# A fused GLA and stick-breaking block on 8 cores: parameters in one early load, the key norm applied to finished scores, and another order of the small steps

### What does this kernel compute?

```
h = rmsnorm(x, g_mix);  z = h @ w_in            # 11 groups of columns
log_a = log_sigmoid(lr @ w_alpha + b_alpha) / 16
# branch A, per head (4 heads, dk 128), chunks of 64, b = cumsum(log_a) in a chunk
past = (q*exp(b)) @ (k*exp(-b)).T;  future = (q*exp(-b)) @ (k*exp(b)).T
attn = where(causal, past, future)              # inside a chunk
o = attn @ v + (q*exp(b)) @ state               # earlier chunks through the state
y_a = (rmsnorm(o) * silu(gate_a)) @ w_out_gla
# branch B, per head (8 heads): stick-breaking, strictly causal
z = q @ k.T * scale
w = exp(log_sigmoid(z) + sum over s<j<t of log_sigmoid(-z_j))
y_b = ((w @ v) * silu(gate_b)) @ w_out_sb
x = x + (sigmoid(m_a)*y_a + sigmoid(m_b)*y_b) @ w_out
x = x + sigmoid(rmsnorm(x) @ w_ple_gate) * (p @ w_ple);  out = rmsnorm(x)
```

### Which lines change?

Four parts.

1. *One early load.* `gains` and `w_lr` become one input `front_in` (128x144, 72 KB), loaded first in ScalarE's queue into `front_raw`. VectorE copies the 16 gains out of it (`gains`), and ScalarE and VectorE wait for that; GpSimd splits the low-rank weights from it. The load of `alpha` (162 KB) moves from SP's queue to ScalarE's, in second place. The load of ka0 goes behind the second x slice, not the first, and its HIGH and LOW parts go behind the second slice too; TensorE does head 0's key products of slices 0 and 1 together.
2. *Norm on finished scores.* `scale_keys` goes. Heads 0 and 1: ScalarE copies the keys to ke128 (`take_keys`). Heads 2 and 3: VectorE multiplies the decays with the keys in PSUM, and frees the bank with the second product. `take_off` copies with the row's 1/rms as its scale, and waits for `block_rstd`. The diagonal parts of all heads get it in one product on VectorE behind the last `take_diag`, and `high_scores` waits for that.
3. *Order of the heads' steps.* ScalarE makes the own forms' decays ahead of enb and eb. VectorE does the own forms and the spanned queries ahead of the decayed keys (but for head 0), and the query pieces' HIGH and LOW parts are moved. TensorE's first diagonal step waits for the decayed keys, the first off step for ke128.
4. *Order in the score loop of branch B.* ScalarE: Abs, Relu, then Exp of the group before and the WT copies, then Exp and Ln. VectorE: the WT rests and the gb and hn LOW parts stand between the product with norm and the scan.

The core of the diff:

```diff
+    front_raw = place("front_raw", [P, 2 * KD + KD * RANK], R1 + 54)
@@ SP
                 sy.dma_start(xt[k][:, :], x_t[k * P:(k + 1) * P, :]).then_inc(x_in[k], 16)
-                if k == 0:
+                if k == 1:
                     load(0)
...
-            sy.dma_start(walp_raw[:, :], alpha).then_inc(alpha_in, 16)
@@ TensorE
                     if n == 0:
-                        pe.wait_ge(gla_done, gla_at(h, "qlate"))
+                        pe.wait_ge(gla_done, gla_at(h, "qlate" if h == 0 else "kd" if h >= 2 else "ki"))
+                        is_taken(pe, ("k", h))
...
-                        pe.wait_ge(gla_done, gla_at(h, "far_1"))
+                        pe.wait_ge(gla_done, gla_at(h, "far_1" if h == 0 else "ke128"))
...
-                for half in range(2):
-                    mm = key_products(0, half, k)
+                for i in ((), (0, 1), (2,), (3,), (4,), (5,), (6,), (7,))[k]:
+                    for half in range(2):
+                        mm = key_products(0, half, i)
@@ ScalarE
-            act.dma_start(gain[:, :], gains[:, 0:KD]).then_inc(gains_in, 16)
-            act.dma_start(wlr_raw[:, :, :].rearrange("p k r -> p (k r)"), w_lr).then_inc(wlr_in, 16)
-            act.dma_start(ple_gain[:, :], gains[:, KD:2 * KD]).then_inc(gains_in, 16)
+            act.dma_start(front_raw[:, :], front_in).then_inc(front_params_in, 16)
+            act.dma_start(walp_raw[:, :], alpha).then_inc(alpha_in, 16)
...
+            def take_keys(h):
+                is_full(act, ("k", h))
+                frees(copy(ke128[h][:, :], at(("k", h))[:, :]), ("k", h))
...
                 ins = copy(dst[:, :, h * OWN:(h + 1) * OWN],
-                               at(("off", h))[:, c0:c0 + OWN * n].rearrange("p (g t) -> p g t", t=OWN))
+                               at(("off", h))[:, c0:c0 + OWN * n].rearrange("p (g t) -> p g t", t=OWN),
+                               small[:, RS + j:RS + j + 1])
...
-            gate_logs(1)
+            take_keys(1)
             is_full(act, "qaT")
             frees(copy(qaT[:, :], at("qaT")[:, :]), "qaT")
+            gate_logs(1)
...
             high_parts("qb", 2)
+            high_parts("qb", 3)
             gate_logs(3)
+            high_parts("qb", 4)
             take_off(1)
-            high_parts("qb", 3)
+            high_parts("qb", 6)
             decays(3)
-            high_parts("qb", KD - 1)
...
+            take_queries(0)
+            high_parts("qb", KD - 1)
+            high_parts("ga", 0)
+            take_queries(1)
             take_off(GH - 2)
-            take_queries(0)
-            high_parts("ga", 1)
-            take_queries(1)
@@ VectorE
-                frees(v.tensor_tensor(ke128[h % 2][:, :], at(("k", h))[:, :], norm[:, :], ALU.mult), ("k", h))
...
+                        k_ = at(("k", h))[:, :]
+                        done_(v.tensor_tensor(enb[i][:, :], k_, enb[i][:, :], ALU.mult))
+                        frees(v.tensor_tensor(eb[i][:, :], k_, eb[i][:, :], ALU.mult), ("k", h))
...
+                own_decayed()
+                queries_later()
+                if h < GH - 1:
+                    low_pieces("qb", h - 1)
+                keys_decayed()
+                if h == GH - 1:
+                    low_pieces("qb", KD - 1)
+                keys_to_end()
...
                 sums(h)
+                if h == GH - 1:
+                    low_pieces("qb", 6)
                 gla_head(h)
...
+            v.tensor_tensor(diag, diag, small[:, RS:RS + NB].rearrange("p (j o) -> p j o", o=1).to_broadcast(
+                [P, NB, GW]), ALU.mult).then_inc(diag_part, 1)
```

More of the change, by code:

```diff
@@ L226, in hybrid_block @@
     epsc = place("epsc", [P, 1], R3 + 24.5)
-    gain = place("gain", [P, KD], R3 + 24.53125)
-    ple_gain = place("ple_gain", [P, KD], R3 + 24.5625)
+    gains = place("gains", [P, 2 * KD], R3 + 24.53125)
+    gain, ple_gain = gains[:, 0:KD], gains[:, KD:2 * KD]
+    front_raw = place("front_raw", [P, 2 * KD + KD * RANK], R1 + 54)
     RAW_AT = [R4 + 4 * i for i in range(RAWS)] + [
@@ L243, in hybrid_block @@
     ssum = place("ssum", [P, T], R1 + 48)
-    wlr_raw = place("wlr_raw", [P, KD, RANK], R1 + 52)
     wlr = place("wlr", [P, KD, 2, RANK], R1 + 52.5, F32R)
@@ L486, in gla_at @@
         def gla_at(h, step):
-            return len(GLA_STEPS) * h + GLA_STEPS.index(step) + 1
+            return sum(len(s) for s in GLA_STEPS[:h]) + GLA_STEPS[h].index(step) + 1
         RMS_ORDER = [[ROW_OWN], ["gla"], ["u"], ["out"]]
@@ L1171, in decays @@
                              scale=1.0 / TAU).then_inc(gate_done, 1)
+                s.activation(enb[i][:, :], Y[i][:, :], ACT.Exp, scale=1.0 / TAU).then_inc(gate_done, 1)
+                s.activation(eb[i][:, :], Y[i][:, :], ACT.Exp, scale=-1.0 / TAU).then_inc(gate_done, 1)
             def take_off(h):
@@ L1638, in _ @@
                     low_slice(0)
+                if i < NB:
+                    dve.wait_ge(z_relu, i + 1)
+                    dve.wait_ge(z_ln, i + 1)
+                    v.tensor_tensor_scan(y[:, ::-1], a[:, ::-1], y[:, ::-1], 0.0, ALU.add, ALU.add).then_inc(cum, 1)
+                    dve.wait_ge(cum, i + 1)
+                    frees(v.tensor_tensor(y, z, y, ALU.subtract), ("z", g))
                 if i == NB - 1:
@@ L1792 @@
     shared = {
-        "x": rows(x[0]), "x_t": rows(x[0].T), "gains": np.concatenate([by_partition(g_mix[0]), by_partition(g_ple[0])], 1),
-        "w_in": rows(w_in[0]), "w_lr": by_partition(w_in[0][:, lr:lr + rank]), "wk_t": rows(w_in[0][:, kb:kb + d].T),
+        "x": rows(x[0]), "x_t": rows(x[0].T), "w_in": rows(w_in[0]),
+        "front_in": np.concatenate([by_partition(a) for a in (g_mix[0], g_ple[0], w_in[0][:, lr:lr + rank])], 1),
+        "wk_t": rows(w_in[0][:, kb:kb + d].T),
         "alpha": alpha_rows(w_alpha[0], b_alpha[0]), "g_gla_out": rows(g_gla_out[0]),
@@ L1798 @@
     }
-    order = ["consts", "x", "x_own", "p_own", "x_t", "x_own_t"] + [n for n in shared if n not in ("x", "x_t")]
+    order = ["consts", "x", "x_own", "p_own", "x_t", "x_own_t", "front_in"] + [
+        n for n in shared if n not in ("x", "x_t", "front_in")]
     maps = []
```

160 lines of the change are left out of this document (84 added, 76 removed).

### Where does the old version spend its time?

How to read it: one execution, slowest core, us unless ns; L and a number is a source line. 1 busy time by engine, 2 the same in 40 slices (tenths; PEclk the granted TensorE clock), 3 DMA queues, 4 the chain that set the end, 5 groups by cost and what they waited for, 6 DMA issues and landing times.

```text
span 454.9 us, 6341 instructions; the slowest of 8 cores (444.3 to 454.9 us)
## 1 busy us (share of the span) xinstructions
PE 397.3 (87%) x2146; PEld 340.9 (75%) x2146; DVE 258.2 (57%) x377; ACT 233.7 (51%) x356; POOL 25.6 (6%) x19
## 2 busy tenths in 40 slices
PE   0799999948869999998689999999999999786982
PEld 0467878837768987897578998998999997664772
DVE  0898956975230660465646546441313467886984
ACT  1998757752040660456637527332225369556774
POOL 1030030000000001000100011021011000000000
PEclk9999999985585999999969999999999999999997
DMA  7993450460022785001200557354128599999501
GB/s 198 316 270 97 92 140 0 104 175 0 1 92 91 237 276 184 0 1 48 93 0 6 179 234 282 101 232 138 47 93 324 169 307 336 308 281 320 175 0 48
DMA packets 35945, 68.19 MB, mean 150 GB/s; under 512 B 2425, under 2 KB 15353, under 8 KB 35914
## 3 DMA queue, kind: packets, MB, share of 16 engines
q1 hardware_dynamic: 35194, 67.46, 46.8%
q10 hardware_dynamic: 720, 0.34, 0.3%
HBM read 67.27 MB, written 0.52 MB: 149 GB/s over the span
## 4 chain that ended last, share of the span: by engine, by line
PE 67%; ACT 11%; DVE 10%; issue 7%; DMA 3%; ACTq 1%; DVEq 0%; SPq 0%
PE psT L930 12%; PE psC L664 7%; PE psT L941 7%; PE psB L687 6%; PE psB L742 5%; DVE LOW L594 4%; PE psA L742 4%; ACT HIGH L1048 4%; PE psA L900 3%; PE psB L951 3%; PE psC L862 3%; PE psA L962 3%; PE psT L723 2%; DMA ple_gain<-in_gains 2%; PE psT L785 2%
## 5 line engine op out<-in xcount | busy, mean ns | idle before, releaser
L594 DVE TENSOR_TENSOR LOW<-RAW,HIGH 128x1024 fp32r<-128x1024 f32 x74 | 87.5, 1218 | 23.7 <-ACT HIGH L1048 23.7
L1048 ACT ACTIVATE HIGH<-RAW 128x1024 fp32r<-128x1024 f32 x74 | 74.5, 1055 | 10.0 <-DMA RAW<-in_w_in 6.0
L930 PE MATMUL psT<-WT,hnh 128*128 128x512 f32 (+1 forms) x192 | 50.0, 347 | 0.0
L930 PEld LDWEIGHTS psT<-WT,hnh 128*128 128x128 f32 x192 | 34.0, 188 | 4.5
L1428 DVE TENSOR_TENSOR ahl<-psT,ahh 128x512 fp32r<-128x512 f32 x8 | 5.5, 692 | 50.0 <-ACT ahh L1048 50.0
L930 PE MATMUL psT<-WT,hnl 128*128 128x512 f32 (+1 forms) x96 | 33.3, 347 | 0.0
L628 POOL TENSOR_TENSOR hnf<-hnf,small 128x1024 f32<-128x1024 f32 x8 | 16.4, 2046 | 269.8 <-DMA hnf<-in_x 269.8
L900 PE MATMUL psA<-HT,QP 128*128 128x512 f32 (+1 forms) x144 | 30.1, 364 | 0.9 <-DVE QP L1428 0.9
L664 PE MATMUL psC<-HIGH,hTo 128*128 128x512 f32 x96 | 29.7, 409 | 0.5 <-DVE LOW L594 0.5
L900 PEld LDWEIGHTS psA<-HT,QP 128*128 128x128 f32 x144 | 24.6, 196 | 5.1 <-issue 1.3
L900 PE MATMUL psB<-HT,QP 128*128 128x384 f32 (+2 forms) x144 | 25.5, 330 | 0.0
(11 more groups left out here) (226 smaller groups left out, 913.6 us busy)
## 6 DMA issues: line engine op xcount, KB each, us to landing
RAW<-in_w_in SPq DMA_DIRECT2D x64, 512.0 KB, 6.0
xt<-in_x_t SPq DMA_DIRECT2D x8, 512.0 KB, 12.0
RAW<-in_wk_t SPq DMA_DIRECT2D x8, 512.0 KB, 4.3
hnf<-in_x SPq DMA_DIRECT2D x8, 512.0 KB, 4.3
RAW<-in_w_out_sb SPq DMA_DIRECT2D x8, 512.0 KB, 7.7
RAW<-in_w_out_gla SPq DMA_DIRECT2D x8, 512.0 KB, 7.4
RAW<-in_w_out SPq DMA_DIRECT2D x8, 512.0 KB, 6.6
RAW<-in_w_ple_gate SPq DMA_DIRECT2D x8, 512.0 KB, 6.3
```

The source lines that it names most:

```text
L594: ins_of(LOW[raw_slot[n]][:, :], raw(n)[:, :], HIGH[high_slot[n]][:, :].bitcast(F32), ALU.subtract).then_inc(w_low, 1)
L930: mm = t.matmul(at((name, k))[:, (g - 4 * half) * P:BANK], h_, WT[:, g:4 * half + 4, j, b, :], start=j == 0 and (a, b) == PASSES[0], stop= ...
L1048: return s.activation(out_, in_, ACT.Copy, scale=scale)
```

### What were the times without the change?

| | us |
|---|---|
| median of 3 runs | 458.63 (456.63 to 460.13) |
| the profiled execution, its own time | 456.5 |
| its span on the slowest core (core 1) | 454.9 |
| spans of the 8 cores | 444.3 to 454.9 |
| TensorE busy, matmul | 397.3 (87%) |
| TensorE busy in 60 to 70, 70 to 80, 80 to 90 us | 10.0, 10.0, 10.0 of 10 |
| VectorE busy | 258.2 (57%) |
| ScalarE busy | 233.7 (51%) |
| DMA, HBM read | 67.27 MB, 149 GB/s over the span |

### What was expected?

It took the stretch from TensorE's 8.3 us stall at qb3, with the clock fall behind it, to the first key query as decisive. 456.5 - 27.0 - 2.8 + 2.0 = 428.7, forecast 429 us, range 420 to 442.

### Faster or slower?

Change in run time: -4.2%.

| | us |
|---|---|
| changed kernel, median of 4 runs | 439.67 (437.83 to 454.87) |
| kernel before, beside it | 458.71 (456.63 to 460.13) |
| ratio | 0.9575, 95% interval 0.9521 to 0.9629 |
| profiled execution of the changed kernel, its span | 437.83, 436.3 |
| forecast | 429, range 420 to 442 |

Faster by 4.2%, and inside the range, but 10.7 above the forecast: of some 28 us expected from the profiled execution (456.5 to 428.7), 18.7 came. In the highest run, as in some of the experiments' runs, the cores of one die show a lower clock and take longer, which happens with every kernel here: comparisons leave such runs out, so the group of e8, e9, e10 and e5 again has no ratio to the kernel before, and of e8 one run and of e10 six cores of its profiled execution are used.

A forecast was written before the change was run, and what follows sets the result against it.

The forecast's parts named there:

- The circle at qb3: Two engines queued behind each other; TensorE stood 8.3 us, from 96.1 to 104.4, for the fourth qb piece's LOW part.
- The walk of the qb and ga stage: First qb piece to first key query, new order timed step by step on the old clock: 27.0 us less.
- the front: Kernel start, one early load in place of three before the first matmul: 2.8 us less, bounds 0 and 5.
- most of the rest is work at 1.2 GHz that now runs at 2.4, since no pause is over 1.4 us: In the qb and ga stage: of 27.0 us less, 8.3 is the stall, most else work back at full clock.
- if the clock falls at the waits for qb7 and ga0: Bound for the qb and ga stage: work behind 105.4 (about 12 us) takes twice as long, 15 less.
- the score stage: Branch B's score loop: LOW gb0 waits for ScalarE, first scan 2.1 us later; 2.0 us more, bounds 0 and 12.
- by that rule each of the four pauses would cost: Score stage: by the skill's rule, TensorE's pauses of 1.5, 2.5, 2.5 and 2.9 us would each take the clock down.
- my 0: Norm on finished scores: no time on TensorE's path, with 1.2 us of room at head 2's bank.
- The clock falls once more: Clock falls at the score stage's pauses or at qb7 (12 us more): 439 to 441, chance 0.18.
- my likeliest case: Whole kernel at 429 us, granted clock 1.00 from 90 to 145 us; chance 0.70.
- The circle stays closed: Qb and ga stage: TensorE still waits over 3 us for one of qb4 to qb7; 452 us, chance 0.07.
- slower: Head 2's key products 6 us later, qb0's bank held for 5 us, clock falls at 92; 462 us, chance 0.05.

The follow-up runs named there:

- e8: Changed kernel with the moves of the HIGH and LOW parts of qb3 to ga0 undone on both engines: 460.16 us in one run.
- e9: Kernel of e5 with LOW of qb7 put back behind head 3's two products of decayed keys: 433.47 us (432.14 to 434.35).
- e10: Kernel of e5 with part 1 undone (old front loads and order): its time says nothing; sums of squares at 34.5 us in the mean of six cores.
- e5: Kernel of e1 with split, diagonal and off copies and head 3's score steps reordered at ga0: 429.34 us, ratio 0.9389; run again, 427.83 to 428.38.
- e2: Kernel before with only the HIGH and LOW parts of qb3 to qb7 and ga0 moved on ScalarE and VectorE: 438.75 us, ratio 0.9573.
- e4: Changed kernel with alpha's load (162 KB) back on SP's queue behind xo: 439.20 us, ratio 0.9601.
- e7: Changed kernel with the off copies of the scores made without the row's 1/rms as scale: 438.44 us in one run.
- e1: Changed kernel with part 4 alone undone, the score loop's old order on ScalarE and VectorE: 435.31 us, ratio 0.9516.
- e3: Changed kernel with LOW of qb7 and ga0, head 2's off copy and head 3's score steps reordered against short waits: 442.63 us, ratio 0.9680.
- e6: Changed kernel with only VectorE's LOW parts of gb and hn moved back behind scan and subtraction: 437.36 us, ratio 0.9557.

### Why was the prediction right or wrong?

**The bound, right.** The circle at qb3 was the thing: moving the splits alone brings as much as the whole change (e2), and all without them brings none (e8).

**The walk of the qb and ga stage, nearly right.** I had LOW of qb7 end at 106.7 and that of ga0 at 110.0 on the old clock. They end at 104.9 and 108.1, with the 2.0 of the front 106.9 and 110.1. Waits: forecast 1.4, 0.6 and 0.3, measured 0.90, 0.61 and 0.22. On the cores where the clock held the stage took 31.3, and my 58.65 less 27.0 is 31.65.

**The failed step: "most of the rest is work at 1.2 GHz that now runs at 2.4, since no pause is over 1.4 us".** I judged each pause by itself. Three pauses under 1 us within 5 us took the clock down on 35 of 40 cores, and ga0 to ga2 ran at 1.2 GHz from 111.3 to 121.6. The stage gave 22.5. My own bound had the case ("if the clock falls at the waits for qb7 and ga0", 15 less), but mis-sized it, since I let the clock stay down over all 12 us of work; it fell only behind the third wait, came back inside the stage, and cost 4.8 and not 12. This is the largest part of the 9.2 us between the expected and the measured difference of the spans.
The Trainium skill ("TensorE: Matmul & The Clock Gate", section "HAM oscillation — how this bites in real kernels") has a DMA wait of about 3 to 5 us at every tile take the clock down again at every tile. I drew on it for pauses of 1.5 to 2.9 in the score stage, which are shorter than those waits, so "by that rule each of the four pauses would cost" went further than that section. At ga0 the waits are shorter still, 0.9, 0.6 and 0.2, and the clock fell all the same on 35 of 40 cores.

**The front, mis-sized.** -2.0 against -2.8 in the profiled executions, -1.7 in the mean of the cores. The load landed 6.2 after its issue, at 7.3 (my bounds were 5.1 and 7.9), but ka0 landed at 12.3 and not 11.3 (10.3 after its issue), its LOW part ended at 14.8 and not 13.6, and keys began at 14.90 and not 13.75.
The Trainium skill ("DMA: Bandwidth & Descriptors", section "Issuing engines are not separate DMA queues") would have made the term 2.1 as I worked it out, by alpha's load running beside the x slices. The trace came out there, and e4 points the same way by one execution.

**Norm on finished scores.** Head 2's bank was free in time: its second product ended at 86.6, which is 88.6 on the old clock against 88.3 in my walk, and TensorE took the bank at 87.29 without a wait. The scale of the off copies was not free (0.62 for seven, e7), and it makes up the wait of 0.22 at head 3's first step. So my 0 was wrong by little in itself, but it fed the pauses that decide the clock.

**The score stage, right in mechanism, mis-sized.** Late subtractions: forecast 2.1, 5.0, 6.5, 7.9, 5.2, 5.3, 2.7, 2.8; measured 2.1, 5.1, 6.8, 8.1, 5.4, 6.8, 4.2, 4.5. Bank waits: forecast 1.5, 2.5, 2.5, 2.9, measured 1.59, 2.53, 1.40, 3.18. The walk holds for five groups; then on this core the z sums of the sixth begin at half clock (granted clock 0.67 in 200 to 210), all behind it is 1.5 later, and TensorE waits 0.83 more for ScalarE ahead of the second weigh. So 4.5, not 2.0. On five of the eight cores the sixth group ends at 67.5 to 67.6 and not 68.7, and the stage is still some 81.5 there: the half clock explains about 1.1 of the miss. e1 measured the price of the order in time: 5.7, near the 5.6 of the mean over the cores.

**Left out.** From the key queries to the z sums core 1 lost 1.2: it waits 0.20, 0.24, 0.80 and 0.64 for LOW parts whose HIGH parts wait for DMA (ScalarE 7.6 us of such waits in this stretch, 6.0 before). I had not walked that stretch. It isn't the change that costs this: before, core 1 had the shortest such stretch of the eight (23.87, the others up to 25.17), and the mean is 24.6 before and after.

**The rivals.** "The clock falls once more", 439 to 441 at 0.18, is where the time came out, and my likeliest case at 0.70 missed. It falls at ga0 for 4.8 and costs less in the score stage than I gave it. That the number fits is in part luck: the rival is one fall worth 10 to 12 at qb7 or in the score stage, and the 9.2 between the spans are made of 4.5 in the qb and ga stage, 2.5 in the score stage, 1.2 of core 1's own, 0.8 at the front and 0.3 at the end. Signs that I had named for a wrong term are there: the granted clock is 0.56 in 110 to 120 and not 1.00, the first key query comes at 123.4 and not 118, and the sums of squares at 33.1 and not 32.5. "The circle stays closed" and "slower" are out by the stall that is gone and the bank that was free.

### What carries over to other kernels?

Where the clock has fallen behind a long stall, taking the stall away isn't enough: list the waits that remain within a few microseconds of each other, even those of half a microsecond, and order the small steps until TensorE finds nearly everything ready; here this was worth 6 us more (e5), about a fifth of that kernel's gain of 28. Move a step only after listing who waits for what it is moved past: e3 turned three short waits into one of 2.7 by that. And don't put work that waits for the other engine's next step ahead of the step that frees a bank: that alone was 4 us (e6).

The best version here is e5, the change without its part 4 and with the order at ga0: ratio 0.9389 (0.9353 to 0.9426) to the kernel before.
